# Own tokens first and halo tokens behind in a kernel's head, with at most two input chunks asked for ahead

**Profiler page.** One profiled execution on the slowest core, in us unless ns is written; L12 is line 12 of the kernel. 1 busy time (PEld: TensorE's weight loads), 2 busy tenths in 40 slices (PEclk: granted clock), 3 DMA queues, 4 the chain that ended last, 5 costly groups with the idle time before them and its releaser, 6 DMA issues.

```text
span 335.2 us, 4971 instructions; the slowest of 8 cores (332.4 to 335.2 us)
## 1 busy us (share of the span) xinstructions
PE 325.4 (97%) x1822; PEld 281.2 (84%) x1822; DVE 250.8 (75%) x445; ACT 190.7 (57%) x364; POOL 46.5 (14%) x46
## 2 busy tenths in 40 slices
PE   6999999999999999999999999999999999999992
PEld 2888878889898998988778899998989999888881
DVE  1798289757698989988689988999979766613445
ACT  3798097337678878787397444564546353321222
POOL 2003100000204537157330000000000000000010
PEclk9799999999999999999999999999999999999997
DMA  7966123221102031012683131275162448200113
GB/s 157 294 193 240 63 66 126 69 80 56 61 4 63 11 126 63 20 53 65 232 247 149 64 125 44 75 260 190 65 195 77 161 114 236 100 2 0 63 63 125
DMA packets 13207, 36.79 MB, mean 110 GB/s; under 512 B 1664, under 2 KB 3328, under 8 KB 13184
## 3 DMA queue, kind: packets, MB, share of 16 engines
q1 hardware_dynamic: 12896, 36.29, 33.4%
q10 hardware_dynamic: 288, 0.20, 0.2%
HBM read 34.38 MB, written 2.10 MB: 109 GB/s over the span
## 4 chain that ended last, share of the span: by engine, by line
PE 92%; issue 3%; DMA 2%; DVE 1%; ACT 1%; POOLq 0%; POOL 0%; SPq 0%; ACTq 0%; DVEq 0%
PE bank L1501 19%; PE bank L1503 19%; PE bank L1502 19%; PE bank L1657 6%; PE bank L1658 6%; PE bank L1655 6%; PE bank L1534 4%; PE bank L1623 3%; PE bank L1608 2%; DMA arena_f<-in_x_t 2%; PE bank L1536 2%; PE bank L1610 2%; PE bank L1636 2%; PE bank L1635 2%; DVE w_lo L972 0%
## 5 line engine op out<-in xcount | busy, mean ns | idle before, releaser
L1501 PE MATMUL bank<-h_hi,w_hi 128*128 128x512 f32 (+1 forms) x192 | 69.9, 364 | 0.1
L1502 PE MATMUL bank<-h_lo,w_hi 128*128 128x512 f32 (+1 forms) x192 | 68.8, 358 | 0.0
L1503 PE MATMUL bank<-h_hi,w_lo 128*128 128x512 f32 (+1 forms) x192 | 68.8, 358 | 0.0
L972 DVE TENSOR_TENSOR w_lo<-raw,w_hi 128x1024 fp32r<-128x1024 f32 (+1 forms) x33 | 40.6, 1241 | 22.2 <-ACT w_hi L610 22.2
L1501 PEld LDWEIGHTS bank<-h_hi,w_hi 128*128 128x128 f32 x192 | 36.2, 189 | 5.7 <-DVE w_lo L972 0.8
L1503 PEld LDWEIGHTS bank<-h_hi,w_lo 128*128 128x128 f32 x192 | 36.2, 189 | 5.7
L1658 PE MATMUL bank<-h_hi,w_lo 128*128 128x256 f32 x144 | 40.6, 282 | 0.0
L1657 PE MATMUL bank<-h_lo,w_hi 128*128 128x256 f32 x144 | 40.6, 282 | 0.0
L1655 PE MATMUL bank<-h_hi,w_hi 128*128 128x256 f32 x144 | 40.5, 281 | 0.0
L1502 PEld LDWEIGHTS bank<-h_lo,w_hi 128*128 128x128 f32 x192 | 36.2, 189 | 4.7
L610 ACT ACTIVATE w_hi<-raw 128x1024 fp32r<-128x1024 f32 (+1 forms) x33 | 31.2, 958 | 14.6 <-PE bank L1503 14.5
(11 more groups left out here) (176 smaller groups left out, 723.8 us busy)
## 6 DMA issues: line engine op xcount, KB each, us to landing
raw<-in_w_in SPq DMA_DIRECT2D x31, 512.0 KB, 3.9
raw<-in_w_ab SPq DMA_DIRECT2D x8, 512.0 KB, 4.5
raw<-in_w_out SPq DMA_DIRECT2D x8, 512.0 KB, 4.8
arena_f<-in_x_t SPq DMA_DIRECT2D x8, 384.0 KB, 9.7
arena_f<-in_x_t SPq DMA_DIRECT2D x4, 512.0 KB, 5.5
arena_f<-in_x SPq DMA_DIRECT2D x4, 512.0 KB, 5.6
out<-arena_f SPq DMA_DIRECT2D x6, 256.0 KB, 2.0
raw<-in_w_in SPq DMA_DIRECT2D x8, 128.0 KB, 8.2
```

Source lines behind the costliest of these rows:

```text
L972: nc.vector.tensor_tensor(w_lo[:, tile_slot(t), 0:n], raw[:, w % RAWS, 0:n], w_hi[:, tile_slot(t), 0:n].bitcast(F32), ALU.subtract).then_i ...
L1501: nc.tensor.matmul(dst, a[0], b[0], start=start, stop=False)
L1502: nc.tensor.matmul(dst, a[0], b[1], start=False, stop=False)
L1503: return nc.tensor.matmul(dst, a[1], b[0], start=False, stop=stop)
```

**Starting point.**

| | before |
|---|---|
| span of the slowest core (core 2) | 335.2 us |
| spans of the 8 cores | 332.4 to 335.2 us |
| TensorE matmul busy | 325.4 us, 97% of the span |
| VectorE, ScalarE busy | 250.8 us, 190.7 us |
| chain that ended last | 92% TensorE, 3% issue, 2% DMA |
| input chunk, 384 KB: issue to landing | 9.7 us median of 8 |
| HBM read | 34.38 MB |

**Task.**

```python
h = rms_norm(x, norm_g)
q, k, v, z_a, u_b, z_b, g_a, g_b = split(h @ w_in)
attn = windowed_gqa(q, k, v, sink) * silu(z_a)       # window |t-s| <= 128, 8 query heads, 2 key heads of 64
pool = multiscale_pool(u_b, pool_w, scale) * silu(z_b)
merged = sigmoid(g_a) * (attn @ w_branch_a) + sigmoid(g_b) * (pool @ w_branch_b)
out = rms_norm(x + merged @ w_out, final_norm_g)
```

**Change tried.** The host lays the transposed tokens out with the own 512 first and the two halo blocks behind. In the head each chunk's own part (256 KB) is loaded by itself, and from the third chunk on it is asked for only when the high part of the second chunk back has been made; loads behind it in the queue wait too. The halo parts come in four loads of two chunks at the end of the head's list. ScalarE and VectorE make high and low parts of own tokens and of halo tokens in separate instructions, the halo ones behind all eight chunks; halo squares are made in one instruction and summed in three. TensorE runs the own columns of all chunks first, the query tile two chunks behind in place of three, and all halo columns just before the last query chunk. The query weights come in four pieces of two chunks in place of two of four.

```diff
@@ -71,6 +71,7 @@
 AHEAD = 3
+IN_FLIGHT = 2
 RAWS = 4
@@ -105,9 +106,10 @@
 EARLY = 3
-EARLY_PIECES = (("k", 0), ("v", 0), ("k", 1), ("v", 1), ("q", 0), ("k", 2), ("v", 2), ("q", 1), ("k", 3), ("v", 3))
+EARLY_PIECES = (("k", 0), ("v", 0), ("q", 0), ("k", 1), ("v", 1), ("q", 1), ("k", 2), ("v", 2), ("q", 2),
+                ("k", 3), ("v", 3), ("q", 3))
 EARLY_TILE = {"k": 0, "v": 1, "q": 2}
-EARLY_CHUNKS = {"k": 2, "v": 2, "q": 4}
+EARLY_CHUNKS = {"k": 2, "v": 2, "q": 2}
 CONSTANTS_AT = INDEX[("za", 0)]
@@ -176,6 +178,7 @@
         xt = arena_f[:, 0:KD * HT].rearrange("p (k t) -> p k t", k=KD)
+        xt_own, xt_halo = xt[:, :, 0:T], xt[:, :, T:HT]
         k_t = arena_f[:, 0:HT]
@@ -236,6 +239,9 @@
+        def in_two(a):
+            return a.rearrange("p (b t) -> p b t", b=2)
+
         def turned_at(m):
...
@@ -414,7 +425,14 @@
             def load_input(k):
-                sp.dma_start(xt[:, k, :], x_t[k]).then_inc(xt_in[k], 16)
+                if k >= IN_FLIGHT:
+
+                    sp.wait_ge(h_hi_done, k - IN_FLIGHT + 1)
+                sp.dma_start(xt_own[:, k, :], x_t[k][:, 0:T]).then_inc(xt_in[k], 16)
+
+            def load_halo(i):
+                sp.dma_start(xt_halo[:, 2 * i:2 * i + 2, :],
+                             x_t[2 * i:2 * i + 2, :, T:HT].rearrange("k p t -> p k t")).then_inc(halo_in[i], 16)
@@ -428,20 +446,24 @@
             load_input(1)
+            load_early(("q", 0))
             load_early(("k", 1))
...
             load_input(2)
-            load_early(("q", 0))
             load_input(3)
+            load_early(("q", 1))
             load_early(("k", 2))
...
             load_input(4)
-            load_early(("q", 1))
             load_input(5)
+            load_early(("q", 2))
             load_early(("k", 3))
...
             load_input(7)
+            load_early(("q", 3))
+            for i in range(4):
+                load_halo(i)
             for w in range(EARLY, NW):
@@ -458,7 +480,7 @@
                     sp.dma_start(xs[:, 2 * i:2 * i + 2, :],
-                                 x_t[2 * i:2 * i + 2, :, OWN].rearrange("k p t -> p k t"))\
+                                 x_t[2 * i:2 * i + 2, :, 0:T].rearrange("k p t -> p k t"))\
                       .then_inc(tokens_in[i], 16)
@@ -703,8 +725,17 @@
                 act.wait_ge(xt_in[k], 16)
-                nc.scalar.activation(h_hi[:, k, :], xt[:, k, :], ACT.Copy,
+                nc.scalar.activation(h_hi[:, k, OWN], xt_own[:, k, :], ACT.Copy,
                                      scale=g_col[:, k:k + 1]).then_inc(h_hi_done, 1)
+
+            def input_halo_hi(k):
+                act.wait_ge(halo_in[k // 2], 16)
+                nc.scalar.activation(halo(h_hi[:, k, :]), in_two(xt_halo[:, k, :]), ACT.Copy,
+                                     scale=g_col[:, k:k + 1]).then_inc(halo_hi_done, 1)
+
+            def halo_squares():
+                act.wait_ge(halo_lo_done, KD)
+                nc.scalar.activation(xt_halo, xt_halo, ACT.Square).then_inc(halo_squared, 1)
@@ -713,7 +744,7 @@
                 act.wait_ge(h_lo_done, k + 1)
-                nc.scalar.activation(xt[:, k, :], xt[:, k, :], ACT.Square).then_inc(squared, 1)
+                nc.scalar.activation(xt_own[:, k, :], xt_own[:, k, :], ACT.Square).then_inc(squared, 1)
@@ -733,33 +764,39 @@
             input_hi(1)
+            split_early(("q", 0))
             split_early(("k", 1))
...
             input_hi(2)
-            split_early(("q", 0))
-            input_square(0)
             input_hi(3)
+            split_early(("q", 1))
             split_early(("k", 2))
             split_early(("v", 2))
+            input_square(0)
+            input_hi(4)
+            input_hi(5)
             input_square(1)
-            input_hi(4)
-            split_early(("q", 1))
-            input_square(2)
-            input_hi(5)
+            split_early(("q", 2))
             split_early(("k", 3))
             split_early(("v", 3))
-            input_square(3)
+            input_square(2)
             input_hi(6)
             input_hi(7)
+            input_square(3)
+            split_early(("q", 3))
             input_square(4)
+            for k in range(KD):
+                input_halo_hi(k)
             input_square(5)
...
             input_square(7)
+            halo_squares()
             scale_distances()
...
                 act.wait_ge(summed, KD - 1)
+                act.wait_ge(halo_summed, 3)
                 nc.scalar.activation(ss_hi, ssq, ACT.Copy).then_inc(ss_hi_done, 1)
@@ -1110,15 +1147,33 @@
                 dve.wait_ge(h_hi_done, k + 1)
-                nc.vector.scalar_tensor_tensor(h_lo[:, k, :], xt[:, k, :], g_col[:, k:k + 1],
-                                               h_hi[:, k, :].bitcast(F32), ALU.mult,
+                nc.vector.scalar_tensor_tensor(h_lo[:, k, OWN], xt_own[:, k, :], g_col[:, k:k + 1],
+                                               h_hi[:, k, OWN].bitcast(F32), ALU.mult,
                                                ALU.subtract).then_inc(h_lo_done, 1)
+
+            def input_halo_lo(k):
+                dve.wait_ge(halo_hi_done, k + 1)
+                nc.vector.scalar_tensor_tensor(halo(h_lo[:, k, :]), in_two(xt_halo[:, k, :]), g_col[:, k:k + 1],
+                                               halo(h_hi[:, k, :]).bitcast(F32), ALU.mult,
+                                               ALU.subtract).then_inc(halo_lo_done, 1)
+
+            def add_halo_squares():
+                dve.wait_ge(halo_squared, 1)
+                nc.vector.tensor_tensor(xt_halo[:, 0:4, :], xt_halo[:, 0:4, :], xt_halo[:, 4:8, :],
+                                        ALU.add).then_inc(halo_summed, 1)
+                dve.wait_ge(halo_summed, 1)
+                nc.vector.tensor_tensor(xt_halo[:, 0:2, :], xt_halo[:, 0:2, :], xt_halo[:, 2:4, :],
+                                        ALU.add).then_inc(halo_summed, 1)
+                dve.wait_ge(halo_summed, 2)
+                nc.vector.tensor_tensor(ssq[:, T:HT], xt_halo[:, 0, :], xt_halo[:, 1, :],
+                                        ALU.add).then_inc(halo_summed, 1)
...
                     dve.wait_ge(summed, k - 1)
-                nc.vector.tensor_tensor(ssq, xt[:, 0, :] if k == 1 else ssq, xt[:, k, :],
+                so_far = ssq[:, 0:T]
+                nc.vector.tensor_tensor(so_far, xt_own[:, 0, :] if k == 1 else so_far, xt_own[:, k, :],
                                         ALU.add).then_inc(summed, 1)
@@ -1135,27 +1190,34 @@
             input_lo(1)
+            split_early(("q", 0))
             split_early(("k", 1))
...
             input_lo(2)
-            split_early(("q", 0))
             input_lo(3)
+            split_early(("q", 1))
             split_early(("k", 2))
             split_early(("v", 2))
+            input_lo(4)
+            input_lo(5)
             dve.wait_ge(warmed, 1)
             add_square(1)
-            input_lo(4)
-            split_early(("q", 1))
-            add_square(2)
-            input_lo(5)
+            split_early(("q", 2))
             split_early(("k", 3))
             split_early(("v", 3))
-            add_square(3)
+            add_square(2)
             input_lo(6)
             input_lo(7)
+            add_square(3)
+            split_early(("q", 3))
+            add_square(4)
+            for k in range(KD):
+                input_halo_lo(k)
+            add_square(5)
             split(INDEX[("k", 0)] + AHEAD)
-            for k in range(4, KD):
-                add_square(k)
+            add_square(6)
+            add_square(7)
+            add_halo_squares()
@@ -1529,13 +1591,14 @@
-                def own_and_halo(t, k, w_part, h_part, start, stop):
-                    stationary = w_part[:, INDEX[t], k * P:(k + 1) * P]
-                    nc.tensor.matmul(bank[DENSE_BANK[t]][:, :], stationary, h_part[:, k, OWN], start=start,
-                                     stop=stop)
-                    return nc.tensor.matmul(halo_bank[t[0]].rearrange("p (b t) -> p b t", b=2),
-                                            stationary, halo(h_part[:, k, :]), start=start and t[0] == "k",
-                                            stop=stop, skip_group_check=True)
+                def own(t, k, w_part, h_part, start, stop):
+                    return nc.tensor.matmul(bank[DENSE_BANK[t]][:, :], w_part[:, INDEX[t], k * P:(k + 1) * P],
+                                            h_part[:, k, OWN], start=start, stop=stop)
+
+                def beside(t, k, w_part, h_part, start, stop):
+                    return nc.tensor.matmul(in_two(halo_bank[t[0]]), w_part[:, INDEX[t], k * P:(k + 1) * P],
+                                            halo(h_part[:, k, :]), start=start, stop=stop,
+                                            skip_group_check=True)
@@ -1543,29 +1606,37 @@
                         pe.wait_ge(split_hi, early_split(t[0], k))
-                        own_and_halo(t, k, w_hi, h_hi, k == 0, False)
```

(34 more changed lines are left out.)

**Estimate beforehand.** The prediction took the head to be bound by input early and TensorE late, with the span following the head. Its terms, -1.3 - 0.9 + 0.4 = -1.8 us, gave 336.2 us, range 333.8 to 338.3 us.

**Outcome.** Run time went up by 1.6%.

The changed kernel took 343.29 us (median), the kernel before 337.99 us; the ratio is 1.0165, 95% interval 1.0138 to 1.0192. It is slower, by 5.3 us of the medians. In some executions a die runs at a lower clock whatever the kernel; the ratios here, and the two times given for the last experiment, leave those out.

The account below looks back on a forecast made before the run.

Parts of the forecast that it names:

- My strongest way to the other side: Head: gate delays chunks 2 and 3, TensorE idles 1 to 2 us, low clock on some core, squares' sum holds it; 339.5 us.
- TensorE would start about 1.3 us earlier: Start of the head, core 2: smaller first chunk, shorter conversion and fewer bytes asked for at once; -1.3 us.
- half of the 1.7 us would come back: Core 2, 10 to 14 us: 1.7 us back if TensorE keeps its clock; half counted, -0.9 us, for a possible chunk 2 gap.
- two chunks in flight cover 4.2 us of matmuls: Head: without halo a chunk with queries is 9 matmuls, 2.1 us, so two in flight cover about 4.2 us.
- estimated 0.6: Head: converting the first chunk at 512 columns takes an estimated 0.6 us, against 0.93 us at 768 columns.
- the 3.5 us of slack at the sums: Sums ready at 32.7 us, used at 36.24 us; late halo work uses up the slack and leaves about 0.4 us of waiting.
- The sum: Total of the forecast's terms for the change in the head: -1.3 - 0.9 + 0.4 = -1.8 us.

Follow-up runs that it names:

- the last experiment: Changed kernel, gate and order kept, halo squares left out, distances scaled in four parts ahead of the fourth, fifth, sixth and eighth chunk; 339.22 and 336.84 us.

**Why the prediction was wrong.**

The main cause: asking for a chunk only when the second chunk back has been converted (the gate) slows the head's loads. The halo tokens, now last in line, are converted only by 27.1 to 29.4 us, where the last conversion before ended by 22.5 to 23.2 us. The sums of squares follow 9.6 us behind the last conversion, before as after, and so come 2.3 us after TensorE wants to reduce them on the slowest core. TensorE idles for those 2.27 us and then works at half clock until about 46 us, which costs another 3.27 us up to the turning of the norm's root (the small matmuls that bring the reciprocal root into row layout; what follows took as long as before): 5.5 of the 5.9 us between the spans (335.2 and 341.1 us). Ahead of that, on these two cores, the earlier start and the starving behind it nearly cancel (-1.33 and +1.69 us); averaged over the eight cores the time up to that wait counts for more, 1.4 of 6.0 us. Without the gate, the new order of loads and work ran as fast as the kernel before (ratio 1.0014, interval 0.9992 to 1.0036). With the gate kept and the chain to the sums cut to 6.5 to 8.0 us (halo squares left out, the scaling of the distances moved ahead), two executions took 339.22 and 336.84 us, where the kernel before took 336.31 to 337.26 us.

Point by point:

- I forecast 336.2 us, between 333.8 and 338.3; it took 343.29 us, slower where I said slightly faster. My strongest way to the other side, 339.5 us and so outside my own range, named the gate, the sums and the low clock. But it put the idle time and the low clock at the third and fourth chunk. On the slowest cores these were converted earlier than before (from 10.35 us, before from 12.16, and from 12.90 us, before from 14.61); the idle time and the low clock that decided came at the sums.
- That TensorE would start about 1.3 us earlier held: 8.26 us before, 6.93 us after on the slowest cores.
- That half of the 1.7 us would come back which TensorE had lost to low clock between 10 and 14 us failed as a step. The low clock early in the head did go on the slowest core, but from its start to the second query tile TensorE needed 1.69 us more, not less, since it starved between chunks. I had reckoned that two chunks in flight cover 4.2 us of matmuls and left out what the round trip holds: landing (4.6 us median for a chunk's 256 KB), conversion (0.72 us, where I had estimated 0.6), and the weight pieces queued behind a waiting request. In the stretch from 10 to 14 us the loads moved 175 GB/s on the slowest core of the changed kernel, and 348 GB/s on the slowest core without the gate.
- That the 3.5 us of slack at the sums would be used up and 0.4 us of waiting remain is the step that decided it: the wait was 2.27 us. I did say that the halo and the sums come late and in more instructions, but I did not price how late the last conversion would be. The extra instructions cost nothing that the traces show: from the last conversion's end to the sums it is 9.6 us with the old order and with the new, with the gate and without, so on the slowest cores the whole delay of the sums, from 32.7 us to 39.0 us, is that of the last conversion, from 23.1 us to 29.4 us. The gate alone, on the old order, already used up that slack (last conversion done by 26.4 us on the slowest core, waits of up to 0.72 us, ratio 1.0069). The order alone left 1.5 us of slack on its slowest core (24.9 us). Together they missed by 2.3 us, and the ratio of both, 1.0165, is more than the two parts' 0.69% and 0.14% add up to, as one would expect where a wait begins only when the slack has run out.
- The sum had no term for the clock behind a late wait. The trace shows a granted clock of 0.51 from 39.1 to 45.7 us, the lower of the two levels, and matmuls of 512 columns 0.43 us apart, where they were 0.23 us apart before the wait. The Trainium skill, "TensorE: Matmul & The Clock Gate", part 1, gives the two levels as 1.2 and 2.4 GHz. The trace agrees: 0.51 is about half. With 12 extra matmuls in the place of the wait the clock stayed at 1.00, the stretch from the reduction to the turning of the root took 4.22 us in place of 7.39, and the kernel took 341.1 us. So the idle time, not the load of that stretch, brought the low clock.
- That the new order alone brought no gain was not what I expected of an earlier start either: on its slowest core TensorE began at 6.40 us and then starved 2.49 us for the third chunk, with the DMA engines fully busy from 10 to 14 us.

Not shown is how the loss of the gate splits between a load's latency and the weight pieces that stand in the same queue behind a waiting request; no run separated them. The trace of the changed kernel gives a hint: on its slowest core every wait of ScalarE that the timeline lists from 10 us to the end of the conversions was for tokens, on another core one of 1.94 us was for a weight piece.

**What to carry to other kernels.**

Before limiting the requests in flight, compare the time that they cover with the whole round trip, conversion and the loads queued behind included. Here 4.2 us of matmuls (an estimate: two chunks of 9 matmuls, 0.23 us each) stood against 4.6 us of landing and 0.72 us of conversion alone. If the cover is too short, later consumers move too, also those with slack. Before a change that delays the end of a load sequence, follow the longest chain from the last byte to the matrix engine, in each engine's own order, and compare its slack with the delay. A wait of that engine costs its length and may cost more than that again in clock (2.27 and 3.27 us here). Moving a wait in a hand-written order can uncover the next one: with the reduction moved three chunks later TensorE waited 1.96 us for a weight instead, and with the scaling of the distances moved behind the sums it waited up to 2.6 us for the root.

**What the hardware showed beyond expectation.**

- A short idle time can cost more than itself: 2.27 us of idling was followed by 6.6 us at 0.51 of the clock, 3.27 us lost; 0.72 us on one core of the run with the gate alone was followed by matmuls 0.43 us apart too, 1.67 us lost.
- The price does not follow the length of the wait. Two other cores of the changed kernel waited 2.79 and 3.07 us and lost 1.67 us to the clock; a core of the run with the gate alone waited 0.66 us, and from the reduction to the turning of the root it took 4.25 us, next to nothing more than the 4.12 us of the kernel before.
- Idle time alone does not say it: with the new order and no gate a core idled 2.49 us ahead of 13.07 us and was granted 1.00 from 10 to 24 us.
- The rest of the program was nearly a constant: from the turning of the root to the end 294.5 to 295.4 us on all 16 cores of the profiles before and after, whatever the head had done. In the experiments it could be more: 296.4 us on the slowest core of the run with the 12 extra matmuls, which waited 1.2 us more far behind the head, and up to 296.6 us where moving the reduction brought the new wait for a weight.
